# A gated-recurrence layer on eight cores: the output normalization of each block becomes a pipeline stage of its own

## The chip, the cores and the metric

The kernel runs on all 8 cores of one Trainium2 chip. Each core computes the whole layer for two of the 16 sequences; nothing passes between the cores. The time is that of the slowest core, in microseconds of the device (us).

## The reference

One layer of a hybrid decoder trunk: a half-step SwiGLU feed-forward part, a mixing part, and another half-step feed-forward part, each behind an RMS norm. The mixing part projects its input once, runs dilated window attention on 8 heads and an HGRN2 recurrence on 4 heads, and projects both together back into the residual stream. The change concerns the recurrence alone:

```
def _hgrn2(q, f_pre, inp, lb):            # per head: state 128 x 128
    f = lb + (1.0 - lb) * sigmoid(f_pre)
    g = log(f);  k = 1.0 - f
    # chunks of 64 positions
    G = cumsum(g);  q_dec = q * exp(G)
    att = tril(q_dec @ (k * exp(-G)).T);  intra = att @ v
    chunk_state = (k * exp(G_last - G)).T @ v;  decay = exp(G_last)
    state = decay * state + chunk_state    # from chunk to chunk
    inter = q_dec @ state_before
    return intra + inter
...
rec = _rms_norm(rec, hg_out_norm) * silu(hg)
x = x + concat(attn_out, rec) @ w_out
```

Sequences are 2048 long, the model is 1024 wide, the feed-forward part 2816; inputs and outputs are float32.

## The kernel before

For each of its two sequences a core runs the same stages in turn: first feed-forward part in two halves, norm, attention in two halves, the recurrence (`hgrn`), the output projection (`wout`), second feed-forward part. All of it is written as a list of operations (`p.op`) with the keys that each reads and writes. Each engine executes its operations in the order in which they were written, and waits on semaphores for those operations of other engines whose results or buffers it needs. So the order in the source is the order on each engine, and an instruction that waits holds everything behind it on its engine.

The recurrence works on 16 blocks for each sequence: 4 heads by 4 stretches of 512 positions, each of 8 chunks of 64. Each block has

- `hg_front`: 24 matmuls of 128x512 (L681), 8 each for query, forget gate and output gate, into PSUM banks 0, 1 and 2; then Sigmoid of the forget gate (L686), of its negative (L688), of the output gate (L690), the product that makes SiLU (L692), the affine map (L695), Ln (L698), the cumulative sum (a scan on DVE, L700), Exp twice (L703, L705), three products on DVE (L707, L710, L714), four transposes on TensorE (L721) and a copy of these by ACT (L723);
- `hg_back`: in four pairs of chunks, one score matmul (L745) with its mask (L749), and per chunk one state matmul (L757), the state update on DVE (L764) and a cast of the new state on ACT (L775); the output of a pair (L781, L786) is collected in PSUM bank 3 and issued one pair later;
- at the end of `hg_back` the normalization: Square (L795), a split in a high and a low bf16 part (L800, L802), two matmuls that sum over the 128 values (L805, L807), Ln and Exp for the inverse root (L810, L813), and two products (L815, L819), the last with the gate.

`hg_front` and `hg_back` are Python generators that yield behind most operations. `interleave` takes a step of each in turn, and in one round `hg_back` of block i, the normalization at its end included, is interleaved with `hg_front` of block i+1. The names on the trace's rows are these: `arena` is the one SBUF buffer from which most tiles are cut, `ps` a PSUM bank, `Sf` the running state, `hTb` the normalized input.

Which functions ACT has loaded matters here. An ACT_TABLE_LOAD is an instruction of its own in the trace, under the line of the activation that it is for.

## Time and profile before

| | us |
|---|---|
| median of the 2 executions shown | 4478.89 |
| these two | 4336.36 and 4621.42 |
| the profiled execution | 4336.36 |
| its span on the slowest core (core 6) | 4334.6 |
| spans of the eight cores | 4309.0 to 4334.6 |
| TensorE busy | 3267.9 (75%) |
| DVE busy | 1356.0 (31%) |
| ACT busy | 1141.4 (26%) |

The times within the span are us from its start. The first sequence's recurrence lies at about 1212 to 1584, the second's at about 3370 to 3739. A row of the timeline has the start, the time from there to the end of the last instruction merged into it, engine, line, operation, output and inputs, and the number merged; in brackets, where the engine was idle before, for how long and what ended it. Some matmul records can be missing, so that a row may count fewer than were issued.

### The profile page before, as it was taken

What the parts mean: (1) busy time and instruction counts of PE and PEld (TensorE: products, weight loads), DVE (VectorE), ACT (ScalarE), POOL (GpSimd) and SP (SyncE); (2) the same over time, 40 slices, a digit from 0 to 9 for tenths busy, and PEclk for the clock granted to TensorE, in tenths of its full rate; (3) what the DMA queues carried; (4) which work ended last, traced back from release to release, by engine and by line L of the source; (5) the groups of instructions that cost most, each with busy time, mean ns of one, the idle gap of its engine ahead of it and who ended that gap; (6) DMA issues with size and microseconds to landing.
All of it is one profiled execution on the core that took longest, in us unless ns stands there. A gap on an engine that the chain in (4) does not pass through costs nothing.

```text
span 4334.6 us, 48401 instructions; the slowest of 8 cores (4309.0 to 4334.6 us)
## 1 busy us (share of the span) xinstructions
PE 3267.9 (75%) x16512; PEld 1604.4 (37%) x16752; DVE 1356.0 (31%) x2755; ACT 1141.4 (26%) x2154; POOL 207.2 (5%) x236
## 2 busy tenths in 40 slices
PE   6989937848664557989979899478487555579899
PEld 3444425425322223434434444254163222234444
DVE  2121144343234433121122211543432344331211
ACT  2111023433344421111021110234333444221110
POOL 1101000000000001001011010000000000011010
PEclk9999957577576668999989999585675766789999
DMA  9627010010200014638296270100102000166371
GB/s 179 81 40 96 9 15 1 1 15 1 25 8 8 1 20 68 93 71 109 49 179 88 37 98 7 15 1 1 15 1 25 8 8 1 20 88 88 78 97 49
DMA packets 256909, 194.63 MB, mean 45 GB/s; under 512 B 29088, under 2 KB 223776, under 8 KB 256672
## 3 DMA queue, kind: packets, MB, share of 16 engines
q0 software_dynamic: 247424, 157.30, 27.8%
q1 hardware_dynamic: 9248, 34.23, 2.2%
q8 instruction: 141, 2.31, 0.2%
q14 instruction: 96, 0.79, 0.1%
HBM read 332.02 MB, written 16.78 MB: 80 GB/s over the span
## 4 chain that ended last, share of the span: by engine, by line
PE 65%; DVE 12%; ACT 8%; issue 7%; DMA 6%; DVEq 0%; ACTq 0%; POOL 0%; SPq 0%; POOLq 0%
PE ps L389 14%; PE ps L372 13%; PE ps L367 13%; PE ps L596 5%; PE ps L681 4%; PE ps L509 4%; PE ps L572 4%; DMA hTb<-ffn_w 4%; PE ps L830 3%; PE ps L333 2%; DVE arena L329 2%; DMA arena<-w_in 1%; PE ps L636 1%; DVE arena L458 1%; DVE arena L456 1%
## 5 line engine op out<-in xcount | busy, mean ns | idle before, releaser
L367 PE MATMUL ps<-hTb 128*128 128x512 bf16 x2752 | 672.3, 385 | 32.9 <-DMA hTb<-ffn_w 28.9
L372 PE MATMUL ps<-hTb 128*128 128x512 bf16 x2760 | 665.1, 381 | 6.1 <-DMA hTb<-ffn_w 3.1
L389 PE MATMUL ps<-arena 128*128 128x512 bf16 x2760 | 607.3, 380 | 3.1 <-issue 0.2
L380 DVE TENSOR_TENSOR arena<-arena,ps 128x512 bf16<-128x512 f32 x352 | 242.2, 688 | 1023.0 <-PE ps L372 975.1
L378 ACT ACTIVATE arena<-ps 128x512 f32<-128x512 f32 x352 | 210.2, 597 | 1020.2 <-PE ps L367 994.9
L367 PEld LDWEIGHTS ps<-hTb 128*128 128x128 bf16 x2816 | 277.5, 99 | 368.8 <-issue 46.2
L372 PEld LDWEIGHTS ps<-hTb 128*128 128x128 bf16 x2816 | 276.6, 98 | 344.2 <-issue 18.2
L389 PEld LDWEIGHTS ps<-arena 128*128 128x128 bf16 x2816 | 274.8, 98 | 326.6 <-issue 1.9
L596 PE MATMUL ps<-arena 128*128 128x128 bf16 (+1 forms) x1968 | 255.9, 308 | 84.5 <-DVE arena L585 43.6
L323 ACT ACTIVATE arena<-resid 128x1024 bf16<-128x1024 f32 x96 | 101.2, 1055 | 743.8 <-PE ps L333 349.3
L333 PE MATMUL ps<-cb_sb,arena 128*128 128x128 bf16 x768 | 84.4, 277 | 250.0 <-DVE arena L329 250.0
L393 DVE SCALAR_TENSOR_TENSOR resid<-ps,resid 128x512 f32<-128x512 f32 x128 | 88.6, 692 | 505.8 <-PE ps L389 505.8
L578 ACT ACTIVATE arena<-ps 128x512 bf16<-128x512 f32 x320 | 177.4, 572 | 220.8 <-PE ps L572 195.3
L430 PE MATMUL ps<-arena,hTb 128*128 128x512 bf16 x496 | 182.0, 532 | 66.1 <-DMA arena<-w_in 64.5
L681 PE MATMUL ps<-hTb,arena 128*128 128x512 bf16 x766 | 229.6, 464 | 0.1
L596 PEld LDWEIGHTS ps<-arena 128*128 128x128 bf16 x1968 | 154.4, 136 | 199.8 <-issue 199.7
L572 PE MATMUL ps<-arena 64*128 64x256 bf16 (+1 forms) x768 | 212.4, 389 | 1.4 <-DVE arena L518 1.4
L721 PE MATMUL ps<-cb_sb,arena 128*128 128x128 bf16 x128 | 18.7, 300 | 245.1 <-DVE arena L714 226.8
L509 PE MATMUL ps<-arena,hTb 128*128 128x256 bf16 x1536 | 176.1, 280 | 0.0
L509 PEld LDWEIGHTS ps<-arena,hTb 128*128 128x128 bf16 x1536 | 166.1, 121 | 9.5
L333 PEld LDWEIGHTS ps<-cb_sb,arena 128*128 128x128 bf16 x768 | 64.5, 124 | 281.0 <-issue 281.0
L585 DVE TENSOR_TENSOR arena<-arena,cb_sb 128x512 bf16<-128x512 bf16 x240 | 101.8, 425 | 208.9 <-ACT arena L578 206.1
(102 smaller groups left out, 2672.9 us busy)
## 6 DMA issues: line engine op xcount, KB each, us to landing
hTb<-ffn_w POOLq DMA_DIRECT2D x176, 512.0 KB, 8.6
arena<-ffn_w POOLq DMA_DIRECT2D x16, 2816.0 KB, 26.4
resid<-x SPq DMA_DIRECT2D x16, 1024.0 KB, 21.6
out<-resid SPq DMA_DIRECT2D x32, 512.0 KB, 2.6
arena<-w_in POOLq DMA_DIRECT2D x12, 512.0 KB, 8.6
arena<-w_in POOLq DMA_DIRECT2D x24, 256.0 KB, 7.5
arena<-w_out POOLq DMA_DIRECT2D x2, 2048.0 KB, 13.9
arena<-w_in POOLq DMA_DIRECT2D x2, 1024.0 KB, 10.4
```

The lines of the kernel that those rows point to most:

```text
L333: p.op("pe", lambda e, kc=kc: e.transpose(out=psb[tb][:, kc, :], in_=xs[:, kc * 128:(kc + 1) * 128], identity=identb), reads=[("xn", slot) ...
L367: p.op("pe", lambda e, kc=kc, b1=b1, cc=cc, th=th, slot=slot: e.matmul(psf[b1][:, :], lhsT=w1s[slot][:, kc, cc * 128:(cc + 1) * 128], rhs= ...
L372: p.op("pe", lambda e, kc=kc, b3=b3, cc=cc, th=th, slot=slot: e.matmul(psf[b3][:, :], lhsT=w3s[slot][:, kc, cc * 128:(cc + 1) * 128], rhs= ...
L378: p.op("act", lambda e, b1=b1, si=si: e.activation(out=sg[si][:, :], in_=psf[b1][:, :], func=AF.Silu), reads=PSK(b1), writes=[("sg", si)])
L380: p.op("dve", lambda e, b3=b3, si=si, c=c, th=th: e.tensor_tensor(out=gT[:, c, th * 512:(th + 1) * 512], in0=sg[si][:, :], in1=psf[b3][:, ...
L389: p.op("pe", lambda e, c=c, bk=bk, t=t, dh=dh: e.matmul(psf[bk][:, :], lhsT=gT[:, c, t * 128:(t + 1) * 128], rhs=w2sb[:, c, dh * 512:(dh + ...
L430: p.op("pe", lambda e, kc=kc: e.matmul(psf[bk][:, :], lhsT=hTm[:, kc, tt * 128:(tt + 1) * 128], rhs=wqk[:, kc, :], start=(kc == 0), stop=( ...
L509: p.op("pe", lambda e, kc=kc, bh=bh, tok=tok: e.matmul(hslot(bh), lhsT=tok(kc), rhs=wv[:, kc, :], start=(kc == 0), stop=(kc == 7)), reads= ...
L572: p.op("pe", lambda e, kap=kap, qap=qap, col=col, nq=nq: e.matmul(pS[:, col:col + nq], lhsT=kap, rhs=qap, start=True, stop=True), reads=rk ...
L578: p.op("act", lambda e: e.activation(out=pt[k][:, 0:tot], in_=pS[:, 0:tot], func=AF.Exp, scale=0.125), reads=PSK(sbk), writes=[("pt", k)])
L596: p.op("pe", lambda e, oap=oap, lhs=lhs, a=a, b_=b_, off=off, first=first: e.matmul(oap, lhsT=lhs, rhs=pt[k][:, off + a:off + b_], start=f ...
L681: p.op("pe", lambda e, kc=kc, bk=bk, i=i: e.matmul(psf[bk][:, :], lhsT=wqfg2[wsl][:, kc, i, :], rhs=hTm[:, kc, cols], start=(kc == 0), sto ...
```

## The change

The normalization is taken out of `hg_back` and becomes a third generator, `hg_out`. In round i the rounds now interleave `hg_out` of block i-1, `hg_back` of block i and `hg_front` of block i+1, and in each turn `hg_back` takes two steps and the others one. Three of the yields are gone (behind the score matmul, behind the state matmul, behind the two summing matmuls). The output is collected in bank 3 or bank 4 in turn, so that scratch matmuls rotate over banks 5 and 7 in place of 4, 5 and 7. The gate has three buffers in place of two, and the space for the third comes from `kk`, which has one in place of two. Nothing that is computed changes.

```diff
--- before.py
+++ after.py
@@ -281,10 +281,14 @@
         for i in range(2):
             qd.append(carve(o, [128, 512], BF16)); o += 1024
             kd.append(carve(o, [128, 512], BF16)); o += 1024
-            kk.append(carve(o, [128, 512], BF16)); o += 1024
+            if i == 0:
+                kk.append(carve(o, [128, 512], BF16)); o += 1024
+            else:
+                kk.append(kk[0])
             kktm.append(carve(o, [128, 4, 128], BF16)); o += 1024
             Sbf.append(carve(o, [128, 8, 128], BF16)); o += 2048
             silg.append(carve(o, [128, 512], BF16)); o += 1024
+        silg.append(carve(o, [128, 512], BF16)); o += 1024
         hsq = carve(o, [128, 512], F32); o += 2048
         hrstd = carve(o, [128, 512], F32); o += 2048
         attm = []
@@ -625,7 +629,7 @@
 
         hbi = [0]
         ami = [0]
-        rot_hb = Rot([4, 5, 7])
+        rot_hb = Rot([5, 7])
         hgc = [0]
 
         def hgrn():
@@ -644,23 +648,33 @@
             p.op("dve", lambda e: e.memset(hscm[:, 0:512:64], 0.0), writes=["hscm"])
             blocks = [(h, cbk) for h in range(4) for cbk in range(4)]
             sts = [dict() for _ in blocks]
-            for st_ in sts:
+            for bi_, st_ in enumerate(sts):
                 st_["sl"] = hbi[0] % 2
+                st_["sg"] = bi_ % 3
+                st_["bo"] = 3 + (bi_ % 2)
                 hbi[0] += 1
             def interleave(gens):
                 gens = list(gens)
                 while gens:
-                    for g in list(gens):
-                        try:
-                            next(g)
-                        except StopIteration:
-                            gens.remove(g)
-
-            interleave([hg_front(0, 0, sts[0])])
-            for i, (h, cbk) in enumerate(blocks):
-                gens = [hg_back(h, cbk, sts[i])]
-                if i + 1 < len(blocks):
-                    gens.append(hg_front(blocks[i + 1][0], blocks[i + 1][1], sts[i + 1]))
+                    for item in list(gens):
+                        g, w = item
+                        for _ in range(w):
+                            try:
+                                next(g)
+                            except StopIteration:
+                                gens.remove(item)
+                                break
+
+            nb_ = len(blocks)
+            interleave([(hg_front(0, 0, sts[0]), 1)])
+            for i in range(nb_ + 1):
+                gens = []
+                if i >= 1:
+                    gens.append((hg_out(blocks[i - 1][0], blocks[i - 1][1], sts[i - 1]), 1))
+                if i < nb_:
+                    gens.append((hg_back(blocks[i][0], blocks[i][1], sts[i]), 2))
+                if i + 1 < nb_:
+                    gens.append((hg_front(blocks[i + 1][0], blocks[i + 1][1], sts[i + 1]), 1))
                 interleave(gens)
 
         def hg_front(h, cbk, stt):
@@ -673,6 +687,7 @@
             lb_h = lbt[:, h:h + 1]
             oml_h = lbt[:, 4 + h:5 + h]
             sl = stt["sl"]
+            sgs = stt["sg"]
             cols = slice(cbk * 512, (cbk + 1) * 512)
             hkeys = [("hTm", cbk * 4 + i) for i in range(4)]
             bq, bf_, bg = 0, 1, 2
@@ -687,10 +702,10 @@
             yield
             p.op("act", lambda e: e.activation(out=B[:, :], in_=psf[bf_][:, :], func=AF.Sigmoid, scale=-1.0), reads=PSK(bf_), writes=[("hB", sl)])
             yield
-            p.op("act", lambda e: e.activation(out=silg[sl][:, :], in_=psf[bg][:, :], func=AF.Sigmoid), reads=PSK(bg), writes=[("silg", sl)])
-            yield
-            p.op("dve", lambda e: e.tensor_tensor(out=silg[sl][:, :], in0=psf[bg][:, :], in1=silg[sl][:, :], op=ALU.mult),
-                 reads=PSK(bg) + [("silg", sl)], writes=[("silg", sl)])
+            p.op("act", lambda e: e.activation(out=silg[sgs][:, :], in_=psf[bg][:, :], func=AF.Sigmoid), reads=PSK(bg), writes=[("silg", sgs)])
+            yield
+            p.op("dve", lambda e: e.tensor_tensor(out=silg[sgs][:, :], in0=psf[bg][:, :], in1=silg[sgs][:, :], op=ALU.mult),
+                 reads=PSK(bg) + [("silg", sgs)], writes=[("silg", sgs)])
             yield
             p.op("dve", lambda e: e.tensor_scalar(out=A[:, :], in0=A[:, :], scalar1=oml_h, scalar2=lb_h, op0=ALU.mult, op1=ALU.add),
                  reads=[("hA", sl), "lbt"], writes=[("hA", sl)])
@@ -714,12 +729,12 @@
             p.op("dve", lambda e: e.tensor_tensor(out=kk[sl].rearrange("p (c t) -> p c t", t=64),
                                                   in0=kd[sl].rearrange("p (c t) -> p c t", t=64),
                                                   in1=dec.unsqueeze(2).to_broadcast([128, 8, 64]), op=ALU.mult),
-                 reads=[("kd", sl), ("hA", sl)], writes=[("kk", sl)])
+                 reads=[("kd", sl), ("hA", sl)], writes=[("kk", 0)])
             yield
             tb = 0
             for i in range(4):
                 p.op("pe", lambda e, i=i: e.transpose(out=psb[tb][:, i, :], in_=kk[sl][:, i * 128:(i + 1) * 128], identity=identb),
-                     reads=[("kk", sl), "cb"], writes=[("ps", 6 + tb)])
+                     reads=[("kk", 0), "cb"], writes=[("ps", 6 + tb)])
             p.op("act", lambda e: e.copy(out=kktm[sl][:, :, :], in_=psb[tb][:, 0:4, :]), reads=[("ps", 6 + tb)], writes=[("kktm", sl)])
             yield
 
@@ -733,7 +748,7 @@
                 p.op("dve", lambda e: e.memset(Sbf[sl][:, 0, :], 0.0), writes=[("Sbf", sl, 0)])
                 yield
                 hgc[0] = 0
-            bo = 3
+            bo = stt["bo"]
             pend = None
             for i in range(4):
                 tt = cbk * 4 + i
@@ -745,7 +760,6 @@
                 p.op("pe", lambda e, i=i, ba=ba: e.matmul(psf[ba][:, 0:128], lhsT=kd[sl][:, i * 128:(i + 1) * 128], rhs=qd[sl][:, i * 128:(i + 1) * 128],
                                                          start=True, stop=True),
                      reads=[("kd", sl), ("qd", sl)], writes=PSK(ba))
-                yield
                 p.op("dve", lambda e, ba=ba, am=am: e.tensor_tensor(out=attm[am][:, :], in0=psf[ba][:, 0:128], in1=hmask, op=ALU.mult),
                      reads=PSK(ba) + ["cb"], writes=[("attm", am)])
                 yield
@@ -758,7 +772,6 @@
                         psf[bc][:, 0:128], lhsT=kktm[sl][cc * 64:(cc + 1) * 64, i, :], rhs=vtm[cc * 64:(cc + 1) * 64, tt, h * 128:(h + 1) * 128],
                         start=True, stop=True),
                         reads=[("kktm", sl), ("vtm", tt)], writes=PSK(bc))
-                    yield
                     so, sn = hgc[0] % 2, (hgc[0] + 1) % 2
                     hgc[0] += 1
                     p.op("dve", lambda e, so=so, sn=sn, c=c, bc=bc: e.scalar_tensor_tensor(
@@ -792,6 +805,12 @@
                     yield from pend()
                 pend = emit_po
             yield from pend()
+
+        def hg_out(h, cbk, stt):
+            sl = stt["sl"]
+            sgs = stt["sg"]
+            bo = stt["bo"]
+            cols = slice(cbk * 512, (cbk + 1) * 512)
             p.op("act", lambda e: e.activation(out=hsq[:, :], in_=psf[bo][:, :], func=AF.Square), reads=PSK(bo), writes=["hsq"])
             yield
             bs = rot_hb.next()
@@ -806,7 +825,6 @@
                  reads=["hhi", "cb"], writes=PSK(bs))
             p.op("pe", lambda e: e.matmul(psf[bs][:, :], lhsT=cb[:, ONEB:ONEB + 128], rhs=hlo[:, :], start=False, stop=True),
                  reads=["hlo", "cb"], writes=PSK(bs))
-            yield
             p.op("act", lambda e: e.activation(out=hrstd[:, :], in_=psf[bs][:, :], func=AF.Ln, bias=EPS, scale=1.0),
                  reads=PSK(bs), writes=["hrstd"])
             yield
@@ -816,8 +834,8 @@
                                                          op0=ALU.mult, op1=ALU.mult),
                  reads=PSK(bo) + ["hrstd", "cf", "hhi", "hlo"], writes=["hsq"])
             yield
-            p.op("dve", lambda e: e.tensor_tensor(out=mixedT[:, 4 + h, cols], in0=hsq[:, :], in1=silg[sl][:, :], op=ALU.mult),
-                 reads=["hsq", ("silg", sl)], writes=[("mixedT", 8 + h, cbk)])
+            p.op("dve", lambda e: e.tensor_tensor(out=mixedT[:, 4 + h, cols], in0=hsq[:, :], in1=silg[sgs][:, :], op=ALU.mult),
+                 reads=["hsq", ("silg", sgs)], writes=[("mixedT", 8 + h, cbk)])
             yield
 
         def wout():
```


The order that results is shown at three places of a round. The first is ACT, from the normalization's Square to the front's Ln. Before, ACT ended a block with Square, the cast, Ln and Exp of the normalization (L795 to L813) and then came to the next front's sigmoids (L686, L688, L690) and its Ln (L698):

```order
L795 ACTIVATE arena<-ps3 128x512
L800 CAST arena<-arena 128x512
L810 ACTIVATE arena<-ps5 128x512
L813 ACTIVATE arena<-arena 128x512
L686 ACTIVATE arena<-ps1 128x512
L775 CAST arena<-Sf 128x128
L688 ACTIVATE arena<-ps1 128x512
L690 ACTIVATE arena<-ps2 128x512
L775 CAST arena<-Sf 128x128
L698 ACTIVATE arena<-arena 128x512
```


Of the change, in the same place (L814 Square, L819 the cast, L828 Ln, L831 Exp; L701, L703, L705 the sigmoids, L713 the front's Ln, L788 the casts of the state):

```order
L814 ACTIVATE arena<-ps3 128x512
L819 CAST arena<-arena 128x512
L788 CAST arena<-Sf 128x128 x2
L828 ACTIVATE arena<-ps5 128x512
L788 CAST arena<-Sf 128x128
L701 ACTIVATE arena<-ps1 128x512
L831 ACTIVATE arena<-arena 128x512
L788 CAST arena<-Sf 128x128
L703 ACTIVATE arena<-ps1 128x512
L705 ACTIVATE arena<-ps2 128x512
L788 CAST arena<-Sf 128x128 x2
L713 ACTIVATE arena<-arena 128x512
```


The normalization's Ln is still ahead of the first Sigmoid, its Exp now lies between the first Sigmoid and the second, and state casts lie among them all.

The second place is TensorE, from one block's transposes to the normalization's matmuls. Before, the transposes (L721) were followed by most of a block's recurrence (L781, L786, L745, L757), of which this is the beginning, ...

```order
L721 MATMUL ps6<-cb_sb,arena 128x128 x4
L781 MATMUL ps3<-arena 128x128
L786 MATMUL ps3<-arena 128x64 x2
L745 MATMUL ps7<-arena 128x128
L757 MATMUL ps4<-arena 128x128
L757 MATMUL ps5<-arena 128x128
```


... and then by the normalization (L805, L807) and the next projection:

```order
L786 MATMUL ps3<-arena 128x64 x2
L805 MATMUL ps7<-arena,cb_sb 128x512
L807 MATMUL ps7<-arena,cb_sb 128x512
L745 MATMUL ps4<-arena 128x128
L681 MATMUL ps0<-hTb,arena 128x512 x8
L681 MATMUL ps1<-hTb,arena 128x512 x8
L757 MATMUL ps5<-arena 128x128
L681 MATMUL ps2<-hTb,arena 128x512 x8
```


Of the change (L736 the transposes, L760 scores, L771 state matmuls, L696 the projection, L824 and L826 the normalization):

```order
L736 MATMUL ps6<-cb_sb,arena 128x128 x4
L760 MATMUL ps7<-arena 128x128
L771 MATMUL ps5<-arena 128x128
L696 MATMUL ps0<-hTb,arena 128x512 x8
L771 MATMUL ps5<-arena 128x128
L696 MATMUL ps1<-hTb,arena 128x512 x8
L760 MATMUL ps7<-arena 128x128
L696 MATMUL ps2<-hTb,arena 128x512 x8
L824 MATMUL ps7<-arena,cb_sb 128x512
L826 MATMUL ps7<-arena,cb_sb 128x512
L771 MATMUL ps5<-arena 128x128
L771 MATMUL ps7<-arena 128x128
```


The projection now comes right behind the transposes and the first state matmul, and the normalization's matmuls, those of the block before, come behind the projection; the rest of the recurrence follows.

The third place is DVE, from the product that makes SiLU (L692 before, L707 now) to the products of the front. Before:

```order
L692 TENSOR_TENSOR arena<-ps2,arena 128x512
L695 TENSOR_SCALAR arena<-arena,lbt 128x512
L749 TENSOR_TENSOR arena<-ps7,cb_sb 128x128
L700 SCALAR_TENSOR_TENSOR arena<-arena 128x512
L764 SCALAR_TENSOR_TENSOR Sf<-Sf,arena,ps4 128x128
L707 TENSOR_TENSOR arena<-ps0,arena 128x512
L710 SCALAR_TENSOR_TENSOR arena<-arena,lbt 128x512
L764 SCALAR_TENSOR_TENSOR Sf<-Sf,arena,ps5 128x128
```


Of the change (L777 the state update, L710 the affine map, L763 the mask, L715 the scan, L722 and L725 the products):

```order
L707 TENSOR_TENSOR arena<-ps2,arena 128x512
L777 SCALAR_TENSOR_TENSOR Sf<-Sf,arena,ps5 128x128
L710 TENSOR_SCALAR arena<-arena,lbt 128x512
L763 TENSOR_TENSOR arena<-ps7,cb_sb 128x128
L777 SCALAR_TENSOR_TENSOR Sf<-Sf,arena,ps5 128x128
L715 SCALAR_TENSOR_TENSOR arena<-arena 128x512
L777 SCALAR_TENSOR_TENSOR Sf<-Sf,arena,ps7 128x128
L722 TENSOR_TENSOR arena<-ps0,arena 128x512
L725 SCALAR_TENSOR_TENSOR arena<-arena,lbt 128x512
```


A state update now stands between the product and the affine map, and another directly behind the scan.

## Rows read from the trace of the kernel before

**Rows 1.** Windows: stretch, its length, then busy time of each engine, PEclk, DMA.
```profile
1212.00:1584.00 372.00, 184.23 (x850) 83.57 (x864) 161.94 (x347) 176.87 (x336) 5.27 (x6) 0.65 0.05 5
```

**Rows 2.** Timeline, TensorE, one block: start, length, engine, line, operation, count.
```profile
1362.80 0.58 PE L807 MATMUL ps<-arena,cb_sb 128*128 128x512 bf16 x1 [2.38 <-DVE arena L802]
...
1363.29 5.63 PE L681 MATMUL ps<-hTb,arena 128*128 128x512 bf16 x16
...
1369.01 1.90 PE L681 MATMUL ps<-hTb,arena 128*128 128x512 bf16 x8
...
1380.00 0.58 PE L721 MATMUL ps<-cb_sb,arena 128*128 128x128 bf16 x4 [8.11 <-DVE arena L714]
...
1386.92 0.61 PE L681 MATMUL ps<-hTb,arena 128*128 128x512 bf16 x1
```

**Rows 3.** Timeline, ACT, the same block.
```profile
1363.48 0.60 ACT L810 ACTIVATE arena<-ps 128x512 f32<-128x512 f32 x1 [1.62 <-PE ps L807]
...
1364.17 0.63 ACT L813 ACTIVATE arena<-arena 128x512 f32<-128x512 f32 x1
...
1369.00 1.28 ACT L686 ACT_TABLE_LOAD   x1 [4.20 <-PE ps L681]
...
1370.79 0.29 ACT L775 CAST arena<-Sf 128x128 bf16<-128x128 f32 x1
...
1371.46 0.60 ACT L690 ACTIVATE arena<-ps 128x512 bf16<-128x512 f32 x1
...
1380.67 0.59 ACT L723 COPY arena<-ps 128x512 bf16<-128x512 bf16 x1 [1.03 <-PE ps L721]
```

**Rows 4.** Timeline, TensorE, the transposes of blocks 0, 1, 15; then 1, 15.
```profile
1226.78 0.58 PE L721 MATMUL ps<-cb_sb,arena 128*128 128x128 bf16 x4 [9.18 <-DVE Sf L731]
...
1243.49 0.58 PE L721 MATMUL ps<-cb_sb,arena 128*128 128x128 bf16 x4 [6.09 <-DVE arena L714]
...
1563.80 0.58 PE L721 MATMUL ps<-cb_sb,arena 128*128 128x128 bf16 x4 [8.12 <-DVE arena L714]
...
3400.79 0.58 PE L721 MATMUL ps<-cb_sb,arena 128*128 128x128 bf16 x4 [6.09 <-DVE arena L714]
...
3718.32 0.59 PE L721 MATMUL ps<-cb_sb,arena 128*128 128x128 bf16 x4 [8.05 <-DVE arena L714]
```

**Rows 5.** Lines, ACT: table loads of the front; busy, mean ns, idle before.
```profile
L686 ACT ACT_TABLE_LOAD x32 | 41.1, 1283 | 116.3 <-PE ps L681 84.8 <-PE ps L745 31.6
...
L698 ACT ACT_TABLE_LOAD x32 | 41.1, 1283 | 38.2 <-DVE arena L695 38.2
```

**Rows 6.** Timeline, ACT, the first norm at the start of the program.
```profile
12.66 0.19 ACT L323 ACTIVATION_READ_ACCUMULATOR arena<-resid 128x1 f32 x1
...
12.92 1.28 ACT L326 ACT_TABLE_LOAD   x1
...
14.21 0.20 ACT L326 ACTIVATE rs<-ms 128x1 f32<-128x1 f32 x1
```

**Rows 7.** Timeline, TensorE: projection matmuls of four blocks.
```profile
1227.15 5.43 PE L681 MATMUL ps<-hTb,arena 128*128 128x512 bf16 x16
...
1249.71 2.76 PE L681 MATMUL ps<-hTb,arena 128*128 128x512 bf16 x6
...
1478.37 4.41 PE L681 MATMUL ps<-hTb,arena 128*128 128x512 bf16 x16
...
1546.58 6.14 PE L681 MATMUL ps<-hTb,arena 128*128 128x512 bf16 x16
```

**Rows 8.** Timeline, DVE, the block of rows 2: scan and state update.
```profile
1375.41 1.22 DVE L700 TENSOR_TENSOR_SCAN arena<-arena 128x512 f32<-128x512 f32 x1 [1.90 <-ACT arena L698]
...
1376.56 0.32 DVE L764 SCALAR_TENSOR_TENSOR Sf<-Sf,arena,ps 128x128 f32<-128x128 f32 x1
```

**Rows 9.** Timeline, ACT and DVE: last normalization of the first sequence.
```profile
1578.17 0.60 ACT L795 ACTIVATE arena<-ps 128x512 f32<-128x512 f32 x1
...
1583.37 0.69 DVE L819 TENSOR_TENSOR arena<-arena 128x512 bf16<-128x512 f32 x1
```

## The prediction

> **What bounds the kernel now.** The change touches one stage only, so I read that stage alone. The windows view gives its length and shows that no engine fills it: of 372 us, TensorE is busy 184, ACT 177 and DVE 162, at a mean granted clock of 0.65 [rows 1]. It is a chain of hand-overs, and what counts is which chain sets the distance from one block to the next. The timeline of TensorE shows this chain for one block [rows 2]: the 24 projection matmuls of the front run from 1363.29 to 1370.91 us (16 in 5.63, after one short matmul 8 in 1.90), then TensorE stands 8.11 us before the four transposes at 1380.00, and the next projection starts at 1386.92, 6.92 us after those transposes. ACT's timeline tells what fills the rest [rows 3]: the table load for Sigmoid starts at 1369.00, when the second projection is ready, and the last sigmoid at 1371.46; from there to the transposes it takes 8.54 us (the second table load, Ln, DVE's scan, two Exp, three products). Behind the transposes come most of the block's recurrence and then its normalization, whose summing matmul L807 heads TensorE's queue in front of the next projection.
>
> From the first of these transposes after the start-up to the last there are 14 such distances in a sequence: 1243.49 to 1563.80 is 320.3 us, 3400.79 to 3718.32 is 317.5 us, or 22.8 us each [rows 4].
>
> **What the change takes off.** Normalization of block i now runs beside block i+1's recurrence. Nothing of it stands between the transposes and the next projection any more, and most of the recurrence of the block goes behind that projection too. What remains there is one wait: in TensorE's new order the projection stands behind the first state matmul L771, which needs the copy L738 of the transposed block. That copy ended 1.26 us after the transposes began [rows 2, 3] and still will. So the projection starts about 1.4 us behind the transposes and not 6.92: 5.5 us are gained here per block.
>
> **What it adds.** ACT's new order puts three things before or among the front's sigmoids. The normalization's Ln (L828) stands in front of the first Sigmoid (L701), and Ln needs the matmuls L824/L826, which TensorE holds behind all 24 projection matmuls. Before, the first sigmoid started with 8 of them still to run. Then the normalization's Exp (L831) falls between the first Sigmoid and the second. In the trace each step from the Ln/Exp functions to Sigmoid has a table load (L686, 32 of them) and each step back has one (L698, 32), while Exp after Ln has none [rows 5]. Sigmoid, Exp, Sigmoid therefore means two more loads. In ACT's order this happens in 11 blocks of each sequence; in the 3 that begin a head (blocks 4, 8, 12) Exp comes before the first Sigmoid and the count stays at two. A load is 1.28 us; the one at 12.92 began 0.07 us after the previous instruction had ended, and the next started 0.01 us after it [rows 6]. I take 1.36 us.
>
> **One new block**, with zero at the start of its predecessor's transposes (small steps of 0.1 us are the gaps between engines in [rows 2, 3]):
> - Projection from 1.4, 7.62 long as in [rows 2], and 0.3 for the short matmuls among it: 9.3. The two summing matmuls follow at the pace of the last eight (1.90/8): 9.8.
> - Ln L828, 0.60 [rows 3]: 10.5. A state cast, which shows of its 0.29 only 0.2 between neighbours: 10.7.
> - Load 1.36, Sigmoid 0.60, load 1.36, Exp 0.63, cast 0.2, load 1.36, and 0.5 to the start of the last sigmoid: 16.7.
> - From there the measured 8.54: 25.2.
> - Two state updates now stand inside that stretch on DVE. One, between the products L707 and L710, shows 0.25 of its 0.32; the other comes behind the scan (1.22, to 1376.63) and its cast on ACT is in front of the first Exp, 0.5 together [rows 8]. 25.9.
>
> That is 3.1 us more than 22.8: 5.5 gained in front, some 5.2 lost by the wait for Ln behind the whole projection (Ln itself and the cast included), 2.7 by two loads, 0.7 by state updates. In the second block of a head the projection comes 1 us sooner, but a state cast that waits on DVE holds the Ln load, so I count it equal. In the three blocks that begin a head, normalization comes before the projection (to 3.8), the projection ends at 12.0, one state update that stands behind it and its cast hold the Sigmoid until 13.1, the last sigmoid starts at 15.7, and with 8.54 and 0.25 the block takes 24.5.
>
> **The sum.** 11 x 25.9 + 3 x 24.5 = 358.4 against 320.3 and 317.5: +79.0. The first block, 16.7 us between 1226.78 and 1243.49 [rows 4], has no normalization beside it, but its second sigmoid now waits for state updates behind the projection: +1.7 in each sequence, +3.4. The end gains: from 1563.80 to 1584.06 it took 20.3 us, because block 14's normalization, block 15's recurrence and block 15's normalization ran in turn; the last of the three is 5.9 us from L795 to the end of L819 [rows 4, 9]. With the first two side by side I get 1.4 for the wait, 7.5 for recurrence and 5.9, so -5.5 in each, -11. Together +71, on an execution of 4336.4 us (a span of 4334.6 and 1.8 around it): **4407 us**. The median shown, 4478.89, is the middle of two executions 6.6% apart; this sum belongs to the lower one, whose profile I read.
>
> Edits that cost nothing: the third gate buffer and the shared kk buffer (its next write is a whole block behind the transposes that read it), the alternating output bank, and two scratch banks in place of three (a scratch bank is freed by a DVE instruction of 0.3 us; TensorE stands idle 8 us in the same block, and recurrence ends some 3 us before the transposes). If that cover went, each of the eight updates could cost up to 0.3 us.
>
> **Bounds.** The projection's first 16 matmuls took 4.41 to 6.14 us over the blocks [rows 7], 1.2 less or 0.5 more than I took; if every block had one end, -34 or +14 us. The two summing matmuls lie between 0.48 and, at L807's 0.58 each, 1.16 us: up to +19. Waits that I have not seen, half a microsecond either way in 28 blocks: 14. Together I allow 4355 to 4455.
>
> **The table load, rule against row.** [Rows 6] show no drain in front of a load although the instruction before it had just ended. The Trainium skill, "ScalarE: Activation LUTs", section "What ACT_TABLE_LOAD costs", gives 1283 ns for the load and another 1380 ns of drain for each switch to a different set. This trace agrees on the first number and shows none of the second; with the page's drain at the three loads that follow ACT work, 66 in all, the sum would be 91 us more.
>
> **The rivals.**
> 1. *A switch costs more when ACT is in full work* (chance 0.08). Of the 64 loads in the stage before, all follow a wait; the new ones and the first Sigmoid's follow directly on an activation. If each cost a second 1.28 us, 3 x 22 x 1.28 = 84 us: 4491 us, slower. It decides from a quarter of that on: 16 us bring the sum over 2%. For it speaks only that the trace has no such load between long activations; against it the load at 12.92 [rows 6]. The rule of the Trainium skill weighed above (ScalarE: Activation LUTs) would come out this way.
> 2. *The projection stays at 1.2 GHz* (chance 0.08). The place is TensorE before the projection, where busy small matmuls gave way to a wait. Six matmuls took 2.76 us at that level [rows 7], so 24 take 11.0 and not 7.6: 3.4 x 28 = 95 us, 4502, slower. Against it: the 16 after the 9 us pause of the first block took 5.43, no longer than others [rows 7].
> 3. *Exp needs no load behind Sigmoid* (chance 0.08): 22 x 2.7 = 60 us less, 4347, no change. The rows show Ln behind Sigmoid, never Exp. The Trainium skill, "ScalarE: Activation LUTs", section "Table sets: the hidden batching unit", lists Exp in two sets and names no Exp in the one of Sigmoid; no run here shows it yet.
> 4. *Normalization is hidden as the split would have it* (chance 0.06): no extra load, and Ln never late. The Sigmoid's load then starts with the second projection, at 7.2 in place of 10.7: 25.9 - 2.7 - 3.5 = 19.7 a block, 22 x 6.2 = 136 us less, 4271; with shorter projections it passes 2%. Against it: on ACT, which runs in order, Ln does stand first.
>
> **How the numbers follow.** Two per cent, about what a measurement of this kernel tells from no change, is 87 us: 4250 and 4423. The forecast has 0.70; its own range 4355 to 4455 reaches over 4423, and I put 0.16 of the 0.70 there. Slower is then 0.16 + 0.08 + 0.08 = 0.32, faster 0.04 (most of rival 4), no change 0.64. The range leaves out rivals 1 and 2 and most of 3 and 4, and holds the forecast.
>
> **What would show it.** In the changed kernel's profile: 22 table loads at L831 and 22 at L703; ACT idle before L828 until L826; from transposes to the next projection 1.4 us; from transposes to transposes 25.9 us; the stage some 400 us. If loads are 64 as before, or if L701 starts while projection matmuls still run, the sum is wrong on the high side; if the transposes come more than 27 us apart, on the low side.

## The result, and the profile after

Against the kernel before, the changed kernel took 1.0179 times as long (95% interval 1.0159 to 1.0199). This ratio compares its four executions at 4410.5 to 4421.0 us with the three of before at 4334.9 to 4341.6, since in the others, ten of each, the cores of one die, or of both, ran at a lower granted clock (in the changed kernel 0.73 to 0.80 and not 0.81). The medians of all executions are 4607.86 us of 14 and 4445.28 of 13. The profiled execution took 4421.04 us, its slowest core (again core 6) 4419.5.

The windows view of the two recurrences (stretch, length, busy time of TensorE, weight loads, DVE, ACT and POOL, granted clock, DMA share, GB/s):

```profile
1220.00:1629.00 409.00, 185.45 (x853) 80.67 (x867) 161.25 (x347) 203.03 (x358) 5.27 (x6) 0.65 0.04 4
3418.00:3829.00 411.00, 187.11 (x850) 81.01 (x864) 161.30 (x347) 203.00 (x358) 5.26 (x6) 0.64 0.04 4
```

The first is now 409 us and not 372 [rows 1]. TensorE and DVE have the same work as before; ACT has 26 us more, about what its new table loads take. The lines view of ACT, table loads of this stage (busy, mean ns, idle before):

```profile
L701 ACT ACT_TABLE_LOAD x32 | 41.1, 1283 | 9.7 <-PE ps L696 9.2
...
L713 ACT ACT_TABLE_LOAD x32 | 41.1, 1283 | 6.3 <-DVE arena L710 3.4 <-DVE arena L763 0.4
...
L831 ACT ACT_TABLE_LOAD x22 | 28.2, 1283 | 0.4
...
L703 ACT ACT_TABLE_LOAD x22 | 28.2, 1283 | 0.4
```

Two lines had 32 each [rows 5]. They still have, and L831 and L703 have 22 each, 44 more loads or 56 us of ACT, 28 in each sequence.

One block on TensorE (timeline; start, length, line, count, idle before in brackets), which answers to [rows 2]:

```profile
1356.16 0.59 PE L736 MATMUL ps<-cb_sb,arena 128*128 128x128 bf16 x4 [2.69 <-DVE arena L729]
...
1357.57 0.26 PE L771 MATMUL ps<-arena 64*128 64x128 bf16 x1 [0.71 <-ACT arena L738]
...
1358.17 3.19 PE L696 MATMUL ps<-hTb,arena 128*128 128x512 bf16 x7 [0.33 <-issue]
...
1361.51 2.29 PE L696 MATMUL ps<-hTb,arena 128*128 128x512 bf16 x8
...
1363.69 1.89 PE L696 MATMUL ps<-hTb,arena 128*128 128x512 bf16 x8
...
1365.63 0.38 PE L826 MATMUL ps<-arena,cb_sb 128*128 128x512 bf16 x1
...
1366.85 0.21 PE L771 MATMUL ps<-arena 64*128 64x128 bf16 x1 [0.68 <-ACT arena L828]
...
1381.96 0.58 PE L736 MATMUL ps<-cb_sb,arena 128*128 128x128 bf16 x4 [4.46 <-DVE arena L729]
```

From transposes to transposes it is 25.80 us. The projection starts 1.6 us behind the transposes, once the state matmul L771 has its copy (the first of the 24 is missing from the trace, so that a row counts 7), and is over at 1365.58. It took 6.92 us from the transposes to it in [rows 2]. But then come 16.4 us to the next transposes, where before there were 9.1.

What fills them is seen on ACT, in the same block, which answers to [rows 3]:

```profile
1366.11 0.60 ACT L828 ACTIVATE arena<-ps 128x512 f32<-128x512 f32 x1 [3.62 <-PE ps L826]
1366.71 0.30 ACT L788 CAST arena<-Sf 128x128 bf16<-128x128 f32 x1
1367.03 1.28 ACT L701 ACT_TABLE_LOAD   x1
1368.32 0.60 ACT L701 ACTIVATE arena<-ps 128x512 f32<-128x512 f32 x1
1368.94 1.28 ACT L831 ACT_TABLE_LOAD   x1
1370.23 0.63 ACT L831 ACTIVATE arena<-arena 128x512 f32<-128x512 f32 x1
1370.77 0.28 ACT L788 CAST arena<-Sf 128x128 bf16<-128x128 f32 x1
1371.07 1.28 ACT L703 ACT_TABLE_LOAD   x1
1372.36 0.60 ACT L703 ACTIVATE arena<-ps 128x512 f32<-128x512 f32 x1
1372.86 0.59 ACT L705 ACTIVATE arena<-ps 128x512 bf16<-128x512 f32 x1
```

Ln of the normalization (L828) starts at 1366.11, behind the normalization's matmul at 1365.63, behind the whole projection; the first Sigmoid's load follows at 1367.03, 9.3 us after the projection began (counted from the matmul that the trace lacks), where it was 5.7 before. Then load, Sigmoid, load, Exp, a short cast, load, Sigmoid run without a gap: the last sigmoid starts at 1372.86, 16.70 us behind the transposes.

The transposes at the ends of the 14 distances, and of the first block, timeline of TensorE, which answer to [rows 4]:

```profile
1235.28 0.59 PE L736 MATMUL ps<-cb_sb,arena 128*128 128x128 bf16 x4 [9.11 <-DVE Sf L746]
...
1254.83 0.59 PE L736 MATMUL ps<-cb_sb,arena 128*128 128x128 bf16 x4 [2.69 <-DVE arena L729]
...
1611.73 0.58 PE L736 MATMUL ps<-cb_sb,arena 128*128 128x128 bf16 x4 [4.46 <-DVE arena L729]
...
3452.71 0.59 PE L736 MATMUL ps<-cb_sb,arena 128*128 128x128 bf16 x4 [2.77 <-DVE arena L729]
...
3811.70 0.59 PE L736 MATMUL ps<-cb_sb,arena 128*128 128x128 bf16 x4 [4.45 <-DVE arena L729]
```

14 distances are 356.9 and 359.0 us, against 320.3 and 317.5 [rows 4]. The first block took 19.6 us. And the last instruction of the stage on DVE, which answers to [rows 9]:

```profile
1627.94 0.69 DVE L837 TENSOR_TENSOR arena<-arena 128x512 bf16<-128x512 f32 x1
```

From the last transposes to its end it is 16.9 us (16.8 in the second sequence); it was 20.3.

### The profile page after: what moved, and what is told of

It reads as the page before. It is cut to its first block, busy times and chain, and to the rows that moved or that the text cites. A ratio compares the mean times of both kernels' runs of the same rounds, so it can differ in the third digit from the quotient of the medians.

```text
span 4419.5 us, 48207 instructions; the slowest of 8 cores (4378.5 to 4419.5 us)
## 1 busy us (share of the span) xinstructions
PE 3278.4 (74%) x16512; PEld 1600.1 (36%) x16752; DVE 1354.4 (31%) x2755; ACT 1193.4 (27%) x2198; POOL 207.2 (5%) x236
## 4 chain that ended last, share of the span: by engine, by line
PE 64%; DVE 11%; ACT 9%; issue 8%; DMA 7%; DVEq 0%; ACTq 0%; POOL 0%; POOLq 0%; SPq 0%
PE ps L393 14%; PE ps L371 12%; PE ps L376 12%; PE ps L600 5%; DMA hTb<-ffn_w 5%; PE ps L696 5%; PE ps L513 4%; PE ps L576 4%; PE ps L848 3%; PE ps L337 2%; DVE arena L333 2%; DMA arena<-w_in 1%; PE ps L640 1%; DVE arena L462 1%; DVE ss L446 1%
## 5 line engine op out<-in xcount | busy, mean ns | idle before, releaser
L371 PE MATMUL ps<-hTb 128*128 128x512 bf16 x2752 | 672.8, 385 | 30.6 <-DMA hTb<-ffn_w 26.8
L337 PE MATMUL ps<-cb_sb,arena 128*128 128x128 bf16 x768 | 83.7, 275 | 250.6 <-DVE arena L333 250.6
L696 PE MATMUL ps<-hTb,arena 128*128 128x512 bf16 x744 | 228.8, 465 | 6.8 <-issue 6.7
L771 PE MATMUL ps<-arena 64*128 64x128 bf16 x256 | 61.0, 246 | 175.8 <-DVE arena L763 81.1
```

The costliest lines, as they stand in the source:

```text
L337: p.op("pe", lambda e, kc=kc: e.transpose(out=psb[tb][:, kc, :], in_=xs[:, kc * 128:(kc + 1) * 128], identity=identb), reads=[("xn", slot) ...
L371: p.op("pe", lambda e, kc=kc, b1=b1, cc=cc, th=th, slot=slot: e.matmul(psf[b1][:, :], lhsT=w1s[slot][:, kc, cc * 128:(cc + 1) * 128], rhs= ...
L696: p.op("pe", lambda e, kc=kc, bk=bk, i=i: e.matmul(psf[bk][:, :], lhsT=wqfg2[wsl][:, kc, i, :], rhs=hTm[:, kc, cols], start=(kc == 0), sto ...
```

## The experiments

Each was compared with the kernel before on the same chip. For every run I split a block in three: from transposes to the start of the projection, the projection, and from its end to the next transposes. These are means over the 30 blocks of the profiled core (in the rows of the changed kernel and of e7, a missing record at the start of some projections moves 0.3 us from the second column to the first; on the cores whose records are complete they read 2.00 and 7.7, 2.03 and 8.1):

| kernel | ratio, 95% interval | to projection | projection | to transposes | one of the 14 distances |
|---|---|---|---|---|---|
| before | 1 | 5.91 | 7.37 | 9.10 | 22.9, 22.7 |
| changed | 1.0179, 1.0159 to 1.0199 | 2.30 | 7.45 | 15.43 | 25.5, 25.6 |
| e1 Ln and Exp together | 1.0023, 0.9974 to 1.0071 | 2.00 | 7.51 | 13.40 | 23.0, 23.3 |
| e2 Ln late | 0.9988, 0.9948 to 1.0027 | 1.54 | 7.92 | 12.65 | 22.3, 22.3 |
| e3 two scratch banks in before | 1.0076, 1.0028 to 1.0125 | 6.52 | 7.80 | 9.09 | 23.9, 23.9 |
| e4 Ln late, front first | none; 4280.4 us | 0.78 | 7.92 | 11.39 | 20.0, 20.3 |
| e5 two more loads in before | none; 4434.3 us | 5.91 | 7.28 | 12.03 | 25.6, 25.6 |
| e6 front first alone | 1.0239, 1.0171 to 1.0307 | 0.81 | 8.38 | 16.93 | 26.6, 26.6 |
| e7 third scratch bank | 1.0234, 1.0180 to 1.0288 | 2.33 | 7.72 | 15.91 | 26.4, 26.4 |
| e8 e4 with a third bank | 0.9797, 0.9734 to 0.9860 | 0.70 | 7.82 | 11.32 | 19.8, 20.0 |
| e9 e8, no yields at the weights | 0.9823, 0.9775 to 0.9871 | 0.38 | 7.99 | 11.36 | 19.8, 19.8 |
| e10 e8 without the split | none; 4302.6 us | 0.98 | 7.70 | 13.02 | 21.9, 21.7 |

My theory was that of the prediction: the distance is set by what stands in front of the front's instructions on ACT, which runs in order, and by each table load there. Rival A was that the loads lie beside other work, rival B that the two scratch banks or the shared buffer make the loss.

**e1: the normalization's Ln and Exp together.**

```diff
 p.op("act", ... out=hrstd, in_=psf[bs], func=AF.Ln ...)
-yield
 p.op("act", ... out=hrstd, in_=hrstd, func=AF.Exp ...)
```

> The changed kernel with one yield less: the normalization's Ln and Exp are issued together, both in front of the first Sigmoid, so that two table loads a block stay. Theory (the wait of Ln behind the projection and two more loads, each on the path): 22 blocks x 2.72 us = 60 us less than the changed kernel's 4415, so 4355, ratio to the kernel before 1.004. Rival A (the loads lie beside other work, the wait alone counts): 4415, 1.018. Rival B (two scratch banks or the shared kk buffer make the loss): 4415, 1.018.

Measured: 1.0023. One yield less takes 1.6 of the 1.8 per cent away: the table loads of the stage are 64 again, and the mean block is 2.4 us shorter. The blocks that had the new loads went from 25.8 to 22.8 us on average, 3.0 less; those that begin a head, which had none, from 24.9 to 24.5. Rivals A and B fall: neither the wait nor the banks changed.

**e2: Ln and Exp issued beside the front's own Ln, the last products behind the front's.**

```diff
+for _ in range(late):          # 5; 8 beside a front that begins a head; 0 in the last two blocks
+    yield
 ...                            # two matmuls, Ln
 yield
 p.op("act", ... func=AF.Exp, scale=-0.5 ...)
 yield
+for _ in range(6): yield       # except in the last two blocks
 p.op("dve", ... out=hsq, in0=psf[bo] ...)
```

The summing matmuls also take their scratch bank only when they are issued.

> The changed kernel with the normalization held back: its two matmuls, Ln and Exp are issued beside the front's own Ln, its two last products behind the front's. No extra loads, and Ln no longer stands in front of the first Sigmoid. Theory: the first Sigmoid is then held by what stands next in front of it on ACT, the cast of the third state, whose matmul is also behind the whole projection: 25.5 - 2.7 - 0.4 = 22.4 us a block, and the blocks that begin a head some 2 us less; 4415 - 22 x 3.1 - 6 x 2 = 4335, ratio 1.000. Rival A (Ln alone holds the Sigmoid): the Sigmoid starts with the second projection, 19.3 us a block: 4270, ratio 0.985. Rival B (banks): 4415.

Measured: 0.9988, and 22.3 us a block, as expected and not the 19.3 of a Sigmoid that only Ln holds back. In blocks that do not begin a head the first Sigmoid starts 11.0 us behind the transposes, in the changed kernel 11.9. ACT's timeline shows what holds it now:

```profile
1370.14 0.30 ACT L789 CAST arena<-Sf 128x128 bf16<-128x128 f32 x1 [3.12 <-DVE Sf L778]
1373.96 0.30 ACT L789 CAST arena<-Sf 128x128 bf16<-128x128 f32 x1 [3.51 <-DVE Sf L778]
1374.27 1.28 ACT L702 ACT_TABLE_LOAD   x1
```

The third state cast (1373.96) waits 3.51 us for its update on DVE, whose matmul is behind the projection, and the Sigmoid's load stands behind that cast. Taking one waiting instruction out of the queue brought the next one into its place.

**e3: the kernel before with two scratch banks and one kk buffer.**

```diff
-rot_hb = Rot([4, 5, 7])
+rot_hb = Rot([5, 7])
-kk.append(carve(o, [128, 512], BF16)); o += 1024     # for each of two
+kk.append(carve(o, [128, 512], BF16)) if i == 0 else kk.append(kk[0])
```

> The kernel before with only two scratch banks (5 and 7) and one kk buffer; order and normalization as before. Theory: nothing, 4336, ratio 1.000 within 0.003. Rival B (banks or the buffer make the loss): at least half of the 79 us, 4376 or more, ratio 1.009 or more.

A miss: 1.0076, 33 us, between theory and rival, and the interval holds the rival's 1.009. In the old order two banks are not free of cost. The state matmul's line in this run, lines view of TensorE (busy, mean ns, idle before and what ended it), and in the kernel before:

```profile
L760 PE MATMUL ps<-arena 64*128 64x128 bf16 x256 | 59.4, 248 | 106.6 <-DVE arena L752 67.7 <-DVE Sf L767 31.4 <-ACT arena L813 5.9
```

```profile
L757 PE MATMUL ps<-arena 64*128 64x128 bf16 x256 | 52.8, 251 | 37.6 <-DVE Sf L764 33.9 <-ACT arena L810 1.0
```

It waited 106.6 us and not 37.6, 67.7 of them for the mask of the scores on DVE, which has to read the bank before the second state matmul may write it. In the old order part of the recurrence lies between transposes and projection, and that stretch grew by 0.6 us a block; the projection took 0.4 longer. Bank and buffer were not run apart, but the trace speaks for the bank: the wait named is on one, and the instruction that writes the shared buffer waited for nothing. The lines view of DVE gives 1.7 us of idle time in front of its 32 executions and no wait that ended any of it:

```profile
L717 DVE TENSOR_TENSOR arena<-arena 128x512 bf16<-128x512 bf16 x32 | 22.0, 689 | 1.7
```

**e5: two more loads in the kernel before.**

```diff
+p.op("act", lambda e: e.activation(out=dmy, in_=cf[:, GOUT:GOUT + 1], func=AF.Exp), ...)
 p.op("act", ... out=B, in_=psf[bf_], func=AF.Sigmoid, scale=-1.0 ...)
```

> The kernel before with one more Exp of one value for each partition between the first and the second Sigmoid of each block, whose result nothing reads: two more table loads in 32 blocks, in full ACT work, and nothing else. Theory (1.28 us for a load, 0.08 around it, all on the path): 32 x (2 x 1.36 + 0.2) = 93 us, 4429, ratio 1.021. Rival (a switch in full work costs a drain as well, 2.66 us): 32 x 5.5 = 176, 4512, ratio 1.041. Rival A (loads beside other work): 4336, 1.000.

One execution, 4434.3 us, against 4429 expected; no interval. The blocks tell it: 12.03 us from projection to transposes in place of 9.10, 2.93 for two loads and the small Exp, and the other two parts unchanged. ACT's timeline:

```profile
1393.72 0.60 ACT L687 ACTIVATE arena<-ps 128x512 f32<-128x512 f32 x1
1394.21 0.29 ACT L777 CAST arena<-Sf 128x128 bf16<-128x128 f32 x1
1394.52 1.28 ACT L689 ACT_TABLE_LOAD   x1
1395.81 0.20 ACT L689 ACTIVATE dmy<-cf_sb 128x1 f32<-128x1 f32 x1
1396.04 1.28 ACT L690 ACT_TABLE_LOAD   x1
1397.33 0.60 ACT L690 ACTIVATE arena<-ps 128x512 f32<-128x512 f32 x1
```

A load starts 0.02 us after the cast before it has ended, takes 1.28, and the activation follows 0.01 later. A switch in the middle of work costs 1.3 us here, and two that wait for a drain as well, the rival's 5.5 us a block, are excluded. The Trainium skill (ScalarE: Activation LUTs, section What ACT_TABLE_LOAD costs) counts such a drain of 1380 ns to a switch; this trace does not agree, with 0.02 us in its place. Exp behind Sigmoid does need a load.

**e6: the front's step first in each round of the changed kernel.**

```diff
 gens = []
+if i + 1 < nb_: gens.append((hg_front(...), 1))
 if i >= 1: gens.append((hg_out(...), 1))
 if i < nb_: gens.append((hg_back(...), 2))
-if i + 1 < nb_: gens.append((hg_front(...), 1))
```

> The changed kernel with the front's step first in each round, and nothing else. The first Sigmoid now stands in front of the normalization's Ln, but Ln and Exp fall one each into the gaps between the three Sigmoids: six table loads a block in place of four. Theory (every load is on the path at 1.36 us, the wait for Ln moves behind the first Sigmoid): the wait that goes and the two loads that come cancel, 25.9 us a block, 4425, ratio 1.020, within 0.005. Rival A (loads lie beside other work): 1.6 us less a block from the earlier projection, 4370, 1.008.

Measured: 1.0239, within the band, and 26.6 us a block where I had 25.9. The projection starts 1.2 us sooner (0.81 against 2.00), takes 0.7 longer, and nothing is gained: with Ln and Exp in the two gaps between three Sigmoids there are six loads in each block that does not begin a head, 27.55 us on average; those that begin a head have two and take 23.2.

**e4: e2 and e6 together.**

> The kernel of e2 (normalization's Ln and Exp beside the front's own Ln, its last products behind the front's), and in each round the front's step is issued first, so that the projection comes right behind the transposes and the first Sigmoid stands in front of the third state cast. Theory (the first Sigmoid is held by whatever stands in front of it on ACT and waits for TensorE behind the projection): transposes to projection 0.4 us, end of projection to the next transposes 11.5, 19.8 us a block against 22.3 in e2; e2's 4331 - 28 x 2.5 = 4261, ratio to the kernel before 0.983. Rival (the cast holds nothing, only the 1.2 us behind the transposes are gained): 4331 - 28 x 1.2 = 4297, 0.991.

One execution can be compared, too few for a ratio: 4280.4 us, with 4329.8 to 4357.1 of the kernel before on that chip, where I had expected 4261. The blocks tell more: 19.8 to 20.3 us on all eight cores. In those that do not begin a head the first Sigmoid now starts 8.8 us behind the transposes.

**e7: a third scratch bank in the changed kernel.**

```diff
-rot_hb = Rot([5, 7])
+rot_hb = Rot([5, 6, 7])
```

> The changed kernel with three scratch banks (5, 6 and 7, 6 being shared with the transposes) in place of two. Two banks cost 1.0 us a block in the old order (e3). Theory: in the new order the recurrence is off the path, so the third bank brings nothing: 4415, ratio 1.018, within 0.004. Rival (the new order pays for the missing bank as well, 0.6 to 1.0 us a block): 4387 to 4398, 1.012 to 1.014.

It brings nothing, but blocks became 0.9 us longer, which neither theory had, and 1.0234 lies above the band. TensorE's row and ACT's rows of one block:

```profile
1362.73 0.23 PE L771 MATMUL ps<-arena 64*128 64x128 bf16 x2 [0.84 <-ACT arena L828]
```

```profile
1361.98 0.60 ACT L828 ACTIVATE arena<-ps 128x512 f32<-128x512 f32 x1 [3.83 <-PE ps L826]
1363.48 0.30 ACT L788 CAST arena<-Sf 128x128 bf16<-128x128 f32 x1 [0.90 <-DVE Sf L777]
1363.80 1.28 ACT L701 ACT_TABLE_LOAD   x1
```

The third state matmul now falls on the bank that Ln still reads, so it waits for Ln (0.84), the third cast waits for it (0.90), and the Sigmoid's load waits behind that cast. It is the queue of e2 once more. The wait that e3 had is there in the changed kernel too, and the third bank takes it away. The lines view of TensorE, the state matmul in the changed kernel and in this one (idle before, and what ended it):

```profile
L771 PE MATMUL ps<-arena 64*128 64x128 bf16 x256 | 61.0, 246 | 175.8 <-DVE arena L763 81.1 <-DVE Sf L777 64.8 <-ACT arena L738 17.2
```

```profile
L771 PE MATMUL ps<-arena 64*128 64x128 bf16 x256 | 56.0, 244 | 130.6 <-DVE Sf L777 94.1 <-ACT arena L828 24.2 <-ACT arena L738 11.4
```

The 81.1 us behind the mask (L763) are gone, and the mean block got no shorter. Whether a bank of its own would return something in the changed order stays open even so: the rotation brought the other wait, 24.2 us in place of 12.4 behind Ln.

**e8: e4 with the three banks of e7.**

> The kernel of e4 with three scratch banks (5, 6 and 7). Theory: as e4, 4261, ratio 0.983, or up to 0.3 us a block less, since recurrence and front are now closer together: 4253, 0.981. Rival of e4: 0.991.

Measured: 0.9797 (two executions, against four of the kernel before), interval wholly below 1, 19.8 and 20.0 us a block with 19.8 expected. It beats both kernels. TensorE and ACT:

```profile
1326.74 0.58 PE L737 MATMUL ps<-cb_sb,arena 128*128 128x128 bf16 x4 [1.98 <-DVE arena L730]
...
1327.12 3.11 PE L697 MATMUL ps<-hTb,arena 128*128 128x512 bf16 x8
...
1332.37 1.90 PE L697 MATMUL ps<-hTb,arena 128*128 128x512 bf16 x8
...
1345.78 0.58 PE L737 MATMUL ps<-cb_sb,arena 128*128 128x128 bf16 x4 [2.69 <-DVE arena L730]
```

```profile
1333.11 0.30 ACT L789 CAST arena<-Sf 128x128 bf16<-128x128 f32 x1 [1.79 <-DVE Sf L778]
1333.43 1.28 ACT L702 ACT_TABLE_LOAD   x1
```

The projection begins 0.38 us behind the transposes, and the Sigmoid's load at 1333.43, 0.8 us before the projection's end at 1334.27, not after it. A state cast still stands in front of that load, but one whose update is done before the projection ends.

**e9: e8 without the yields behind the weight loads that begin a head.**

```diff
 p.op("pool", ... out=wqfg2[wsl][:, :, i, :] ..., dma=True)
-yield
```

The delay `late` of e2 is 5 here beside every front, since the three yields are gone.

> The kernel of e8 without the three yields behind the weight loads that begin a head, so that in these blocks too the projection comes right behind the transposes. Theory (order alone decides): 1.4 to 2 us less in 6 blocks, 8 us off e8's 4253, so 4245, ratio to the kernel before 0.978. Rival (something else holds these blocks, their weights for one): 4253, 0.980.

A miss in size: the projection starts at 0.38 us in all blocks, as the edit wants, but takes longer in these (8.4 on average in the six; 7.1 to 7.8 in e8), so that the six lose 0.4 us each and not 1.4 to 2, and the 14 distances 0.1 in the mean. The ratios can't tell: 0.9823 and 0.9797 are the same within their intervals, which hold theory and rival.

**e10: e8 with the split undone.**

```diff
-if i >= 1: gens.append((hg_out(blocks[i - 1]...), 1))
-if i < nb_: gens.append((hg_back(blocks[i]...), 2))
+if i < nb_: gens.append((back_out(blocks[i]...), 2))     # recurrence, then its normalization
```

> The kernel of e8 with the split undone: each block's normalization is issued behind its own recurrence, in the same round; front first, two steps of the recurrence a turn and three scratch banks stay. Theory (the order of the front against what waits decides, and the split by itself only moves the normalization out of the stretch before the transposes): Square, cast and subtraction now stand in front of the transposes on ACT, DVE and TensorE and hold them some 1.3 us; 21.1 us a block, 4253 + 36 = 4289, ratio 0.989. Rival (the split is what makes e8 fast): the old 22.8 us a block or more, 1.000.

Two executions, 4302.6 and 4302.9 us, with 4328 to 4351 of the kernel before on that chip: some 0.9% less, no interval. 19.5 to 21.8 us in most blocks, near what I had worked out, but 24.9 to 26.3 in those that begin a head. There the normalization falls among the front's own steps: on DVE the front's product L725 stands behind the normalization's first product, which waits for its Exp, and from the last sigmoid to the transposes it takes 12.9 us, in e8 9.3. DVE's timeline:

```profile
1317.35 0.75 DVE L840 SCALAR_TENSOR_TENSOR arena<-ps,cf_sb,arena 128x512 f32<-128x512 f32 x1 [2.56 <-ACT arena L836]
```

A faster kernel seems possible without the split. Against e10, the split with the delays of e2, which e10 has not, is worth 1.0 us in most blocks and 5.1 in those that begin a head, 1.9 in the mean.

## Why the prediction was right, and where it failed

The mechanism and its size were right. 4407 us on an execution of 4336.4 is 1.016; measured was 1.018.

- *Projection 1.4 us behind the transposes*: 1.6. The gain over before is nearer 5 us than 5.5, since the block of [rows 2] has 6.92 us there and the mean of the blocks that do not begin a head 6.2.
- *Ln behind the whole projection holds the first Sigmoid*: ACT's last wait before the Sigmoid is for L826, and the Sigmoid moves when what stands in front of it is taken out: 11.9 us behind the transposes in the changed kernel, 11.0 in e2 without Ln, 8.8 in e4 with the third state cast out of its way and the projection sooner. (Before, what started with eight projection matmuls still to run was its table load, at 1369.00, not the Sigmoid itself.)
- *Two more loads, 2.7 us, in 11 blocks of each sequence*: 22 new loads at each of two lines. They cost 3.0 us in such a block by e1 and 2.93, with the small Exp, by e5. Rivals 1 (a drain) and 3 (no load for Exp) are out.
- *25.9 us a block, 24.5 in those that begin a head*: 25.1 to 26.8, and 24.5 to 25.4. The 14 distances: 358.4 worked out, 356.9 and 359.0 measured. Only its account of the difference does not hold: the block of [rows 2, 3] is 23.6 us long and not 22.8, and what it calls 5.2 lost comes to 4.4 by its own rows (15.3 us from projection to last sigmoid against 8.2, without the two loads). The two slips cancel, and the sum goes by the 25.9 alone.
- *Rival 2, the projection at 1.2 GHz throughout*: it took 7.7 us on average where all records are there, 7.4 before.
- *Rival 4, hidden as the split would have it*: not in this order. e8 has it, at 19.8 and 20.0 us a block; that the rival gave 19.7 is in part luck, since e8 is another order with a sooner projection.

Two terms were mis-sized. The first block took 2.8 and 3.3 us more than before and not 1.7: its first Sigmoid, too, stands behind a state cast, the second one, and its way from the last sigmoid to the transposes is 1.1 to 1.2 us longer. The end gained 3.4 and 3.5 us and not 5.5: the last block's recurrence took 9.5 us from its first state matmul to its last cast, and not 7.5, a term for which the prediction shows no row. On TensorE, in the first sequence, its third state matmul stands behind the summing matmuls of the block before, which wait for DVE:

```profile
1616.12 0.63 PE L826 MATMUL ps<-arena,cb_sb 128*128 128x512 bf16 x1 [1.63 <-DVE arena L763]
```

Together these two terms make 7 us. From the first transposes to the last product the two recurrences grew by 77 us, and not by 71; 1.8% of 4336 is 78. The profiled executions are 85 us apart, and the rest lies outside these two stretches. And one sentence had a wrong reason: that two scratch banks cost nothing. In the old order they cost 33 us (e3), so the cover that I named, TensorE's idle time, was not where the wait fell. What they cost in the new order is open (e7).

What failed outright is the last step, "this sum belongs to the lower one, whose profile I read", and the range of 4355 to 4455 built on it. The range holds the four executions that the ratio compares, but the median of all 14 is 4607.86 us, 153 above its upper end: the other ten took 4492.7 to 4783.9. The two executions shown, 6.6% apart, had said that a kernel's median can lie far above its profile; I named this and gave it no share of the range. The bounds were those of the sum, not those of the executions for which it was to stand.

## What to carry to other kernels

When independent chains are interleaved by hand on an engine that runs in order, write down for each engine what stands in front of the first instruction of the chain that sets the period, and ask of each what it waits for; one instruction that waits for the far end of another engine's long burst undoes the overlap. Take one such instruction away and look at the next. On ACT, keep functions of one table set together across the chains, not only within each: here one yield between an Ln and an Exp was worth 1.6% of the kernel.

## What the runs showed of the hardware

A table load in full work costs 1.28 us and 0.02 to 0.03 around it (e5), no more than after a wait. And a projection that starts sooner is not done as much sooner: at 0.38 us behind the transposes it took 7.99 us on average (e9), at 5.91 us 7.37 (before). In the block of the changed kernel shown above, its first 3.19 us (7 matmuls recorded) have a granted clock of 0.50, which is 1.2 GHz, behind 7 us, from 1349 to 1356, in which TensorE was busy for 1.15; its last 1.89 us (8 matmuls) have 1.00, which is 2.4 GHz.
